# Layer 0's differential attention: output by token, norm on six columns, tiles turned on TensorE

### What is the reference?

```python
def rms_norm(x, gain):
    xf = x.astype(f32)
    y = xf * lax.rsqrt(jnp.mean(xf * xf, axis=-1, keepdims=True) + EPS)
    return (y * gain.astype(f32)).astype(x.dtype)

def diff_core(q1, q2, k1, k2, v, lam):
    scale = DH_A ** -0.5
    p1 = jax.nn.softmax(jnp.einsum('bhqd,bhkd->bhqk', q1, k1).astype(f32) * scale, axis=-1)
    p2 = jax.nn.softmax(jnp.einsum('bhqd,bhkd->bhqk', q2, k2).astype(f32) * scale, axis=-1)
    return jnp.einsum('bhqk,bhkd->bhqd', (p1 - lam * p2).astype(v.dtype), v)

def diff_attention(...):
    ...
    o = over_query_blocks(lambda a, b_: diff_core(a, b_, k1a, k2a, va, lam), (q1, q2))

    def post(t):
        return merge_heads(rms_norm(t, subln) * (1.0 - lam_init))
    ...
```

### What was edited?

The weighing matmul swaps its operands, so that the output has the tokens on the partitions: `dq[:, e]` now holds six tiles of 128 tokens by 128 features. ScalarE squares each tile as its unit is done and adds along the row (24 squares of 128 columns), and takes the root of a head's six sums; VectorE takes the reciprocal of these six columns and multiplies the head's 768 columns with them (`scale_out`, in items 39, 45 and 51 and at the end). The `sub` events are now turns of the tiles by TensorE, and VectorE reads them out of PSUM times the gain (`finish_out`), ahead of the minima of its item. The matmuls with ones, the squares and roots of 256 and 512 columns and the reciprocals of 256 and 512 columns are gone for the output.

```diff
@@ -1019,7 +1019,7 @@
             front_no["sub", i_] = len(front_no)
         normed_no = {}
         for e_ in front_no:
-            if e_[0] in ("norm", "head", "sub"):
+            if e_[0] in ("norm", "head"):
                 normed_no[e_] = len(normed_no)
 
         def diff_unit(u):
@@ -1028,15 +1028,16 @@
             return e, t, CTX if t < 2 else T
 
         def square_no(kind, i):
-
 
             if kind == "norm":
                 return i
             if kind == "rows":
-                return 16 + (0, 4, 8, 14)[i] + 1
-            if kind == "head":
-                return 16 + (0, 4, 8, 14)[i // 2] + 2 + i % 2
-            return 16 + (12, 18, 20, 22)[i // 2] + i % 2
+                return 16 + 4 * i + 1
+            return 16 + 4 * (i // 2) + 2 + i % 2
+
+        def out_sums(e):
+
+            return small[:, 32 + 6 * (e % 2):38 + 6 * (e % 2)]
 
 
         def pe_front(pe, n):
@@ -1090,6 +1091,13 @@
                     pe.wait_ge(s["front_read"], 2 * (12 + 3 * (i // 2) + 2) + h + 1)
                     for t in range(BOTH[h][1] // P):
                         mm = pe.transpose(ps[:, 7, t * P:(t + 1) * P], dv_raw[h][:, t * P:(t + 1) * P], ident)
+                    mm.then_inc(s["front_post"], 1)
+                    return
+                if kind == "sub":
+                    pe.wait_ge(s["diff_scaled"], i // 2 + 1)
+                    c0, cn = BOTH[i % 2]
+                    for t in range(cn // P):
+                        mm = pe.transpose(ps[:, 7, t * P:(t + 1) * P], dq[:, i // 2, c0 + t * P:c0 + (t + 1) * P], ident)
                     mm.then_inc(s["front_post"], 1)
                     return
                 pe.wait_ge(s["front_square"], square_no(kind, i) + 1)
@@ -1132,7 +1140,7 @@
                 pe.wait_ge(s["front_post_read"], front_no["turn", 2 * e + 1] + 1)
                 pe.wait_ge(s["diff_copied"], u + 1)
                 for j in range(nk // P):
-                    mm = pe.matmul(ps[:, 6, 2 * P:3 * P], dv[e % 2][:, j, :], dpt[:, u % 2, j * P:(j + 1) * P],
+                    mm = pe.matmul(ps[:, 6, 2 * P:3 * P], dpt[:, u % 2, j * P:(j + 1) * P], dv[e % 2][:, j, :],
                                    start=(j == 0), stop=(j == nk // P - 1))
                 mm.then_inc(s["diff_out"], 1)
 
@@ -1193,21 +1201,19 @@
                     act.wait_ge(s["front_post"], front_no[("rows", e - 1) if e else ("norm", 13)] + 1)
                     square("rows", h, dq[:, e, c0:c0 + cn], 0)
                 else:
-                    if e >= 3:
-                        act.wait_ge(s["front_post"], front_no["sub", 2 * (e - 3) + 1] + 1)
-                    else:
-                        act.wait_ge(s["front_post"], front_no[("head", 2 * e - 1) if e else ("norm", 15)] + 1)
+                    act.wait_ge(s["front_post"], front_no[("head", 2 * e - 1) if e else ("norm", 15)] + 1)
                     square("head", h, dk[e % 2][:, c0:c0 + cn], 1)
 
-            def square_out(e):
-                act.wait_ge(s["diff_taken"], 6 * e + 6)
-                if e < 2:
-                    act.wait_ge(s["front_post"], front_no["head", 2 * e + 5] + 1)
-                else:
-                    act.wait_ge(s["front_post"], front_no["sub", 2 * e - 1] + 1)
-                for h in range(2):
-                    c0, cn = BOTH[h]
-                    square("sub", h, dq[:, e, c0:c0 + cn], 1)
+            def square_out(u, at):
+                e, t, _ = diff_unit(u)
+                act.wait_ge(s["diff_taken"], u + 1)
+                if u:
+                    act.wait_ge(s["diff_squared"], u)
+                act.activation(fsq[:, 1 if at % 6 < 3 else 0, 0:P], dq[:, e, t * P:(t + 1) * P], ACT.Square, accum_out=out_sums(e)[:, t:t + 1]
+                               ).then_inc(s["diff_squared"], 1)
+                if u % 6 == 5:
+                    act.wait_ge(s["diff_squared"], u + 1)
+                    act.activation(out_sums(e), out_sums(e), ACT.Sqrt, bias=eps_ap, scale=1.0 / P).then_inc(s["diff_root"], 1)
 
             def root(kind, i):
                 ev = front_no[kind, i]
@@ -1221,7 +1227,7 @@
                 at = normed_no[kind, i]
                 if at >= 2:
                     act.wait_ge(s["front_normed"], at - 1)
-                scale = dict(norm=1.0, head=1.0 / 64, sub=1.0 / P)[kind]
+                scale = dict(norm=1.0, head=1.0 / 64)[kind]
                 act.activation(froot[:, c0:c0 + cn], ps[:, 7, 0:cn], ACT.Sqrt, bias=eps_ap, scale=scale).then_inc(s["front_post_read"], 1)
 
             def copy(u):
@@ -1265,19 +1271,15 @@
                         copy(u - 1)
                     if u < UNITSF:
                         exp(u)
+                    if u >= 2:
+                        square_out(u - 2, at)
                 if 24 <= at < 48 and (at - 24) % 6 < 4:
                     square_raw(at)
-                if at in (41, 47, 53):
-                    square_out((at - 41) // 6)
-                if sub_event(at) is not None:
-                    root("sub", sub_event(at))
                 if at == 51:
                     act.wait_ge(s["diff_out"], 18)
                     act.wait_ge(s["front_roped"], 8)
                     act.dma_start(pb_[:, :], dram["masks"]).then_inc(s["tables_landed"], 16)
-            square_out(3)
-            root("sub", 6)
-            root("sub", 7)
+            square_out(UNITSF - 1, ITEMSF)
 
         def dve_front(dve, n):
             for c in (0, 2 + CTX, GW - 2):
@@ -1341,11 +1343,20 @@
                 dve_link(dve, n, dve.reciprocal(r, r))
                 if kind == "norm":
                     dst, weight = gd_piece(i // 2, h), P ** -0.5 if i < 8 else 1.0
-                elif kind == "head":
+                else:
                     dst, weight = dk[(i // 2) % 2][:, c0:c0 + cn], v("diff_gain", 1)
-                else:
-                    dst, weight = dq[:, i // 2, c0:c0 + cn], v("subln")
                 dve.scalar_tensor_tensor(dst, dst, weight, r, ALU.mult, ALU.mult).then_inc(s["front_normed"], 1)
+
+            def scale_out(e):
+                dve.wait_ge(s["diff_root"], e + 1)
+                dve_link(dve, n, dve.reciprocal(out_sums(e), out_sums(e)))
+                y = dq[:, e].rearrange("p (t f) -> p t f", f=P)
+                dve.tensor_tensor(y, y, out_sums(e).unsqueeze(2).to_broadcast([P, NCH, P]), ALU.mult).then_inc(s["diff_scaled"], 1)
+
+            def finish_out(i):
+                c0, cn = BOTH[i % 2]
+                dve.wait_ge(s["front_post"], front_no["sub", i] + 1)
+                dve.tensor_scalar(dq[:, i // 2, c0:c0 + cn], ps[:, 7, 0:cn], v("subln"), None, ALU.mult).then_inc(s["front_post_read"], 1)
 
             def finish_turn(i):
                 e, h = i // 2, i % 2
@@ -1416,6 +1427,8 @@
                     gate_columns()
                 if at == 8:
                     dve_gates_log(dve, n)
+                if sub_event(at - 1) is not None:
+                    finish_out(sub_event(at - 1))
                 now, late = front_event(at), front_event(at - 1)
                 if now and now[0] == "turn":
                     finish_turn(now[1])
@@ -1423,12 +1436,12 @@
                     shift(at - 31)
                 if late and late[0] != "turn":
                     finish(*late)
-                if sub_event(at - 1) is not None:
-                    finish("sub", sub_event(at - 1))
                 if at >= 31 and at - 31 < UNITSF:
                     combine(at - 31)
                 if at >= 32:
                     take(at - 32)
+                if at in (39, 45, 51):
+                    scale_out((at - 39) // 6)
                 if 26 <= at < 48 and (at - 26) % 6 == 0:
                     rope("dq", (at - 26) // 6)
                 if 29 <= at < 48 and (at - 29) % 6 == 0:
@@ -1440,8 +1453,10 @@
                 if at == 29:
                     dve.wait_ge(s["ada_read"], ADA_FRONT[0] + ADA_FRONT[2])
                     dve_link(dve, n, dve_ada_scale(dve, 0, 1))
-            for i in (5, 6, 7):
-                finish("sub", i)
+            finish_out(5)
+            scale_out(3)
+            finish_out(6)
+            finish_out(7)
 
 
         def pe_delta(pe, n):
```

More of the change, by code:

```diff
@@ L193, in build @@
                  "front_done", "front_read", "front_post", "front_post_read", "front_square", "front_normed", "front_roped",
-                 "diff_half", "diff_scores", "diff_top", "diff_exp", "diff_p", "diff_turned", "diff_copied", "diff_out", "diff_taken", "phase_done", "act_chain", "dve_chain", "pool_chain", "setup_ready", "small_hi", "small_parts", "gates_rows", "gates_staged",
+                 "diff_half", "diff_scores", "diff_top", "diff_exp", "diff_p", "diff_turned", "diff_copied", "diff_out", "diff_taken", "diff_squared", "diff_root", "diff_scaled", "phase_done", "act_chain", "dve_chain", "pool_chain", "setup_ready", "small_hi", "small_parts", "gates_rows", "gates_staged",
```

### What does the profiler show before the change?

The page is one execution under the profiler, slowest core; times in us unless marked ns, Lnnn a source line. Parts: engine busy times, 40 slices in busy tenths (PEclk is TensorE's granted clock), DMA queues, the critical chain, the costliest instruction groups (busy, mean ns, idle before and its releaser), DMA issues.

```text
span 3815.6 us, 63461 instructions
## 1 busy us (share of the span) xinstructions
PE 3533.1 (93%) x25934; PEld 3136.3 (82%) x25934; DVE 1658.9 (43%) x2702; ACT 1274.0 (33%) x1832; POOL 1047.9 (27%) x432
## 2 busy tenths in 40 slices
PE   6898878889999999999899999998999999989998
PEld 4777667777888887888678888878999988789998
DVE  4966654434221234665442244545313455553132
ACT  3545432232111112455343223353422233534222
POOL 1211112212222232111134442122444421124443
PEclk9999989999999999999999999999999999999999
DMA  4310000002422321111123232111222221122222
GB/s 189 128 65 28 30 1 2 2 29 94 163 106 100 121 68 48 39 40 45 51 80 102 88 99 63 49 40 61 88 92 90 88 67 45 40 67 90 92 88 88
DMA packets 65313, 273.63 MB, mean 72 GB/s; under 512 B 9840, under 2 KB 10992, under 8 KB 62064
## 3 DMA queue, kind: packets, MB, share of 16 engines
q1 hardware_dynamic: 61120, 268.04, 20.6%
q10 hardware_dynamic: 4016, 3.03, 0.3%
HBM read 268.95 MB, written 2.10 MB: 71 GB/s over the span
## 4 chain that ended last, share of the span: by engine, by line
issue 60%; PE 20%; POOL 11%; DVE 6%; ACT 1%; DMA 1%; POOLq 0%; SPq 0%; ACTq 0%; DVEq 0%
POOL w_lo L368 10%; PE ps L380 10%; PE ps L1050 3%; DVE arena L1341 2%; DVE arena L1327 1%; DMA raw<-in_even_in 1%; PE ps L1135 1%; PE ps L1546 1%; PE ps L1552 0%; DVE arena L1348 0%; PE ps L1113 0%; PE ps L1455 0%; PE ps L1123 0%; POOLq L365 0%; PE ps L1126 0%
## 5 line engine op out<-in xcount | busy, mean ns | idle before, releaser
L368 POOL TENSOR_TENSOR w_lo<-raw,w_hi 128x1024 fp32r<-128x1024 f32 (+1 forms) x380 | 975.4, 2567 | 2487.1 <-ACT w_hi L315 2487.1
L315 ACT CAST w_hi<-raw 128x1024 fp32r<-128x1024 f32 (+1 forms) x380 | 419.7, 1104 | 1510.0 <-PE ps L380 1189.7
L380 PE MATMUL ps<-act_hi,w_hi 128*128 128x264 f32 (+2 forms) x2688 | 660.7, 316 | 32.5 <-POOL w_lo L368 26.9
L380 PE MATMUL ps<-act_lo,w_hi 128*128 128x264 f32 (+2 forms) x2688 | 657.6, 314 | 0.0
L380 PE MATMUL ps<-act_hi,w_lo 128*128 128x264 f32 (+2 forms) x2688 | 657.1, 314 | 0.0
L380 PEld LDWEIGHTS ps<-act_hi,w_hi 128*128 128x128 f32 x2688 | 453.6, 189 | 78.5 <-issue 31.4
L380 PEld LDWEIGHTS ps<-act_hi,w_lo 128*128 128x128 f32 x2688 | 455.7, 189 | 32.3
L380 PEld LDWEIGHTS ps<-act_lo,w_hi 128*128 128x128 f32 x2688 | 455.6, 189 | 31.5
L509 DVE TENSOR_TENSOR nscr<-nscr,ps 128x264 f32<-128x264 f32 (+2 forms) x154 | 71.4, 499 | 799.2 <-PE ps L380 769.7
L380 PE MATMUL ps<-ff_hi,w_hi 128*128 128x264 f32 (+2 forms) x1232 | 299.2, 312 | 0.0
L380 PE MATMUL ps<-ff_hi,w_lo 128*128 128x264 f32 (+2 forms) x1232 | 299.2, 313 | 0.0
(11 more groups left out here) (415 smaller groups left out, 5701.7 us busy)
## 6 DMA issues: line engine op xcount, KB each, us to landing
raw<-in_gu SPq DMA_DIRECT2D x176, 512.0 KB, 3.3
arena<-in_ada SPq DMA_DIRECT2D x24, 2048.0 KB, 8.2
raw<-in_dn SPq DMA_DIRECT2D x64, 704.0 KB, 4.0
raw<-in_in SPq DMA_DIRECT2D x56, 512.0 KB, 3.4
raw<-in_even_in SPq DMA_DIRECT2D x28, 512.0 KB, 3.4
raw<-in_odd_in SPq DMA_DIRECT2D x24, 512.0 KB, 3.4
raw<-in_out SPq DMA_DIRECT2D x16, 512.0 KB, 3.4
raw<-in_even_out SPq DMA_DIRECT2D x8, 512.0 KB, 3.4
```

Of the source, the lines that this page charges most:

```text
L315: act.copy(w_hi[:, j, 0:cols], raw[:, j, 0:cols]).then_inc(s["hi_ready"], 1)
L368: pool.tensor_tensor(w_lo[:, j, 0:cols], raw[:, j, 0:cols], w_hi[:, j, 0:cols].bitcast(F32), ALU.subtract).then_inc(s["lo_ready"], 1)
L380: mm = pe.matmul(ps[:, 2 * j + b, 0:cn], wt[:, j, w], acts[:, k, c0:c0 + cn], start=(k == 0 and wt is w_hi and acts is hi), stop=(k == kt ...
```

### What were the times without the change?

| what | value |
|---|---|
| median of 3 runs | 3838.32 us (3835.16 to 3841.02) |
| the profiled execution's own time | 3817.43 us |
| its span | 3815.6 us |
| mean granted TensorE clock | 0.969 |
| busy over the span: TensorE matmul, VectorE, ScalarE | 93%, 43%, 33% |
| 300 to 340 us (part of the front stage): TensorE, VectorE, ScalarE busy | 37.37, 23.76, 22.95 us |
| 460 to 480 us: the same | 17.30, 10.62, 8.69 us |
| 480 to 500 us: the same | 9.29, 14.61, 9.12 us |
| granted clock in 460 to 480, 480 to 500, 500 to 520 us | 1.00, 0.85, 0.67 |

### What happened to the run time?

About level: a run takes 0.28% less time than it did.

Over ten timed runs each, the changed kernel takes 3822.7 us (median, 3817.26 to 3830.0) against 3835.0 us (3832.96 to 3841.02) before. The ratio is 0.9972, 95% interval 0.9964 to 0.9981: faster by 10.7 us, between 7.3 and 13.8 us.

A forecast was written before the change was run, and what follows sets the result against it. TensorE's products and the loop of scores, minima, exponentials and turn pace the items; one head's norm runs alone in the tail. Gains 5.7 + 0.8 = 6.5 us give 3831.8 us, range 3825 to 3838.

The forecast's parts named there:

- the tail: Behind the front stage's last item: one head's norm runs alone, 11.7 us become 6.0, giving back 5.7 us.
- The items: Front stage's items: six wide reciprocals go, mostly hidden already; small scalings and squares fall into idle time; gain 0.8 us.
- The reciprocal in item 50: VectorE's longest wide reciprocal, 3.3 us, ends on the chain, but TensorE has other work: at most 0.6 us gained.
- a delay of about 0.7 us at item 44: TensorE's row sums wait for VectorE's read of turned tiles, about 0.7 us; item 44 gains like item 50 or less.
- The rival: 24 squares with sums delay exponentials and row sums, 12 us against 6 of gain: 3844 us; chance of slower 0.06.

The follow-up runs named there:

- the odd one of 213.8 us: First trace of the kernel before, no edit: span 3815.6 us, against a mean span of 3831.9 us over 59 executions of that kernel.
- second trace of before: The kernel before, traced again with no edit: span 3835.5 us at a mean clock of 0.962.
- second trace of the changed kernel: The changed kernel, traced again with no edit: span 3824.6 us.
- five test kernels: Heads 2-3 changed (0.9964); heads 0-1 changed (0.998); changed kernel held back by unread reciprocals (0.9984); before without head 3's wide reciprocals (0.9979); before held back likewise (1.001).

### Why was the prediction wrong?

**The main cause of the gain** is the shorter norm of the attention output at the end of the front stage. From the last eviction of an item (VectorE's copy of its products out of PSUM) to the next stage's first work it took 15.5 us before and 10.4 after, in three traces each: 5.1 us. Another 2.4 us lie between the items: 33 to 55 took 220.6 to 220.9 us in four traces with the items of before, leaving out the odd one of 213.8 us, and 218.2 to 218.6 in four with the change. Together that is 7.5 us of the 10.7 us that the ratio of the timed runs gives (interval 7.3 to 13.8). With the change in the first two heads alone the items took 2.1 us less and the tail was the same; with the change in the last two alone the tail took 5.2 us less and the items 0.2.

**What failed in the forecast.** The mechanism of the tail was right. Three other terms put the time out of the range. The items were put at 0.8 us of gain and gave 2.4, in large part by a shift of work that the forecast did not contain. The stages behind the front stage had no term at all, and ran some 3 us shorter by the traces, without a cause that the runs settle. And the gain was taken off the median of three runs, 3838.3 us, where ten runs of the kernel before gave 3835.0.

**The tail** was forecast to give back 5.7 us by replacing wide reciprocals with a square, a root with its table load, a small reciprocal, a multiply, turns and reads. It gave 5.1. The order and every part were as named. The turns were under-priced: behind TensorE's waits they took 0.67 us for two and 1.13 for four, against 0.4 and 0.8; the two reads took 0.50 and 0.75 us, against 0.4 and 0.7. The table load was 1.28 us and, as forecast, not hidden: ScalarE could not begin it before it had squared the last tile. The Trainium skill gives about 1283 ns for it (ScalarE: Activation LUTs, What ACT_TABLE_LOAD costs), which is the 1283 ns of this trace. The forecast spoke of one head's norm that runs alone there; in fact three wide reciprocals stood in the tail of before, one of head 2 and two of head 3 (3.35, 1.75 and 3.35 us), and only five, not six, in the items. The 11.7 us that the forecast put for the tail before were read from a trace and hold all three, so its sum did not suffer by this.

**The items** were forecast to give 0.8 us, and gave 2.4. The forecast took VectorE's wide reciprocals to be hidden behind ScalarE's exponentials and TensorE's products, apart from item 50. Over the items 33 to 55 of the second traces TensorE stood idle for 29.9 us before and 27.7 after, while its busy time hardly changed (191.0 and 190.4 us) and the mean granted clock was 0.92 in both. The largest wait stands in item 46, and it has a cause of its own. These are a multiply of 256 columns on VectorE, the split of the weights on GpSimd and the sum of squares on TensorE, with its wait in brackets, in the second trace of before (start us, us):

```profile
386.87 2.44 DVE L1371 TENSOR_SCALAR arena<-arena,vec 128x256 f32<-128x256 f32 x1
386.35 2.82 POOL L368 TENSOR_TENSOR w_lo<-raw,w_hi 128x1024 fp32r<-128x1024 f32 x1 [14.33 <-ACT w_hi L315]
396.48 2.04 PE L1103 MATMUL ps<-arena,base 128*128 128x512 f32 x2 [4.46 <-ACT arena L1178]
```

the same in the odd first trace of before:

```profile
385.81 0.35 DVE L1371 TENSOR_SCALAR arena<-arena,vec 128x256 f32<-128x256 f32 x1
386.91 2.84 POOL L368 TENSOR_TENSOR w_lo<-raw,w_hi 128x1024 fp32r<-128x1024 f32 x1 [15.96 <-ACT w_hi L315]
393.32 1.10 PE L1103 MATMUL ps<-arena,base 128*128 128x512 f32 x2 [0.74 <-ACT arena L1178]
```

and in the second trace of the changed kernel:

```profile
387.46 0.35 DVE L1382 TENSOR_SCALAR arena<-arena,vec 128x256 f32<-128x256 f32 x1
391.92 2.37 POOL L368 TENSOR_TENSOR w_lo<-raw,w_hi 128x1024 fp32r<-128x1024 f32 x1 [18.07 <-ACT w_hi L315]
398.51 1.10 PE L1111 MATMUL ps<-arena,base 128*128 128x512 f32 x2 [2.10 <-ACT arena L1186]
```

The multiply took 2.44 us in all five traces in which it began while GpSimd's instruction ran (four with the items of before, and the one with heads 2 and 3 changed), and 0.35 us in all six in which it was done before that began (the odd trace, four with the change, and the one with heads 0 and 1 changed). Those 2.1 us lie on VectorE's way to the minima and exponentials that the sum waits behind. VectorE is not earlier there in the changed kernel; GpSimd is later, since it follows TensorE's products of item 45, which ended at 390.8 us instead of 385.2. That TensorE is late there is a loss of the change, as told below. So a good part of what the items gave comes from a shift that took a collision away, and not from the lighter norm: luck, as far as the forecast goes. How large a part is not separated by a run; the multiply alone is 2.1 us. Against the odd trace, which has no such collision, the items of the changed kernel are 4.4 to 4.8 us slower.

The lighter norm has a share too, and part of it the forecast had priced only in the tail: two sums with the matrix of ones took TensorE 0.43 and 0.86 us a head, the turns in their place 0.22 and 0.44. From one end of TensorE's products to the next, the items 40 to 42 lose 1.5 us, 43 to 47 win 1.0, 48 to 51 win 1.4 and 52 to 55 win 1.6. The reciprocal in item 50, which the forecast priced at no more than 0.6 us, lies in the third of these. How each splits between work and clock is not separated.

That the clock takes part is seen in the step from item 52 to 53. From the end of one item's products to the end of the next it took 15.6 us before and 14.6 with the change. (By VectorE's evictions it is 12.3 and 10.1 us, but 1 us of that is only that the multiply of head 2 now stands ahead of the eviction of item 52: with heads 2 and 3 alone changed that eviction came 1.1 us later and the step was 11.2 us, while TensorE's step stayed 15.6.) In the second trace of before, TensorE's pieces there, after a wait of 3.6 us for VectorE, were these (start us, us; L1113 is the turn, L1123 to L1128 the scores, L1135 the weighing):

```profile
457.07 1.51 PE ps L1113 x6
458.59 0.72 PE ps L1123
459.31 0.43 PE ps L1125
459.74 0.85 PE ps L1126
...
461.02 0.43 PE ps L1128
461.45 2.20 PE ps L1135 x12
463.65 5.46 PE ps L1050 x24
469.11 0.65 PE ps L1113 x6
```

and in the second trace of the changed kernel, after a wait of 3.6 us too (L1121, L1131 to L1136 and L1143 are the same pieces):

```profile
455.26 1.27 PE ps L1121 x6
456.53 0.72 PE ps L1131
457.25 0.43 PE ps L1133
457.68 0.85 PE ps L1134
...
458.97 0.27 PE ps L1136
459.24 1.54 PE ps L1143 x12
460.77 5.47 PE ps L1051 x24
```

The same turn of six tiles takes 1.51 us right after the wait and 0.65 us at the next one; the weighing of twelve products 2.20 us in one kernel and 1.54 in the other. The swap of the weighing's operands isn't the reason: behind the last item, where both kernels have waited 1.2 to 1.3 us, it took 1.58 us in each. The mean granted clock from the turn to the end of the weighing was 0.56 before and 0.69 after: in the changed kernel the clock came back about 2 us sooner after the wait. With heads 0 and 1 alone changed TensorE's step was 14.6 us too, though head 2's norm there is the old one. The Trainium skill says that the gate's window is free-running and "doesn't reset when your kernel starts" (TensorE: Matmul & The Clock Gate, Part 1: The HAM clock gate); by that rule such steps differ with where in time the work falls, and the traces agree in that one and the same step, from item 32 to 33, took 9.4, 10.3 and 11.8 us in three traces of the kernel before.

**The losses between the items.** The forecast put a delay of about 0.7 us at item 44, where TensorE's row sums must wait for VectorE's read of the turned tiles. It came, and was larger: TensorE waited 1.18 us there, and then did the products of item 45 in 7.7 us instead of 5.7, at a mean clock of 0.69 (381 to 391 us).

```profile
378.38 1.50 PE L1106 MATMUL ps<-base,arena 128*128 128x2 f32 x12 [1.18 <-DVE arena L1359]
```

Together with the next loss, that delay is what moved GpSimd's instruction out of VectorE's way. The forecast did not see the loss at items 39 to 41: 20.2 us from eviction to eviction in the traces of the changed kernel, against 18.7 us in the second trace of before and also with heads 2 and 3 alone changed. There the small root had left ScalarE's table in place, so that it copied the turned probabilities 1.7 us sooner; TensorE did its products sooner, waited 2.1 us instead of 0.65 for the squares of the keys, and then ran its turn of six tiles at the lower clock, 1.51 us instead of 0.84. Both losses are inside the net 2.4.

**The unchanged stages** had no term in the forecast. Here the numbers don't close by work alone: 7.5 us of work against 10.7 us measured, or 9.9 in mean spans. By the traces another 3.0 us lie behind the front stage, where three traces of the changed kernel alone spread over 7 us. The mean granted clock of the changed kernel is 0.0006 higher, which goes with 1.8 us at the 3.1 us per 0.001 that the executions show. With the same two terms the spans of five test kernels, which carry a part of the change, its gain given back, or a shortened or lengthened tail, come out to within 0.1 to 2.6 us, while work alone misses them by up to 7 us. Some of this is double counting, since a shorter wait of TensorE also raises the mean. One stretch is seen directly: sixteen products of the modulation at 40 us, far ahead of the changed code, took 3.2 and 3.3 us in two traces of before (mean clock 0.66 and 0.70 from 40 to 45 us), and 1.83 us at 1.00 in the third and in all three of the changed kernel. It didn't carry over to the time: by item 33 the two kernels were level. Why a build with the change, or a part of it, is granted more clock in unchanged code is not settled, and the shift of the later stages isn't ruled out as a reason. Holding the kernel before back by 6 us cost 3.8 us by the ratio (interval -0.8 to 8.4); holding the changed kernel back by 5.85 us lengthened its mean span by 2.4 us, and one later stretch of unchanged instructions then took 114.6 us instead of 120.3. With the interval's lower end at 7.3 us, the remainder over the work may also be no more than the spread of the runs.

**The starting point.** Of the 9.1 us between the forecast 3831.8 and the measured 3822.7, 3.3 are the base, 1.0 is the work that was under-counted (1.6 too little in the items, 0.6 too much in the tail), and 4.8 are the rest of the difference of medians. The forecast gain of 6.5 us lay just under 0.2% of the time, 7.7 us, and the measured 10.7 lies over it; its work alone, 7.5 us, would not.

**The rival**, that 24 squares of 0.5 us would lie on the path of the exponentials and make the kernel slower, did not come: a square with its sum took 0.48 us, 11 us in all on ScalarE, and all of it but the last one, in the tail, ran behind an exponential while ScalarE had time to spare before its next copy.

### What carries over to other kernels?

A norm in the layout where its statistic is one number per partition needs a reciprocal of a few columns; where the statistic is spread over the free dimension it needs one of all of them. Here that was 0.2 us against 1.7 and 3.4 us, and it counted fully only where the work ran alone, at the end of the stage. What such a change wins between overlapped items can't be read from one item's chain: list TensorE's waits over all of them, ask at which clock it works after each, and look for instructions that changed their length without having been changed. Measure such steps on the engine that sets the pace, since an eviction on another engine can move without moving the time. For effects of a few us in a program of 3.8 ms, take more than one trace of each kernel and compare stretches with the same instructions, since one trace can be 16 us off the usual one.

### What did the runs show of the hardware?

- The same instructions on the same chip type took 9.4, 10.3 or 11.8 us for one item, and 114.6 or 120.8 us for one stage, at different granted clocks (0.83 to 1.00 against 0.72 to 0.77 in the last 30 us of the 114.6 and the 120.8).
- Within one kernel, 0.001 of mean granted clock went with 3.1 us of span.
- After a wait of 3.6 us, TensorE did six turns of 128 columns in 1.51 us, against 0.65 us once it was busy: at granted clocks of 0.50 and 1.00, the lower and the upper level.
- A multiply of 256 columns on VectorE took 2.44 us in the five traces in which GpSimd was in an instruction of 128 x 1024 when it began, and 0.35 us in the six in which GpSimd was not.
- VectorE's reciprocal of 512 columns took 3.35 us and of 256 columns 1.74 us, while a multiply of 768 columns by a broadcast column took 0.96 us.
